# Five buffers of a gather ring join it at steps 46 and 156 instead of at step 256

### What does this kernel compute?

```python
def block(hb):                       # 128 tokens
    ...                              # product-key top-k: expert (128, 8, 16), weights g
    u = expert_u[expert]
    v = expert_v[expert]
    a = jax.nn.gelu(jnp.einsum('td,thkd->thk', hb, u), approximate=False)
    return jnp.einsum('thk,thkd->td', g * a, v)
```

### What does the change do?

The number of buffers in the ring is no longer taken from one bound. Each buffer has a step from which it may be taken: 0 for rows 0 to 10, 156 for rows 11 to 13, 46 for rows 14 and 15. The first gather into a new buffer waits for the fifth turn of the latent chunks (rows 14, 15) or for the last product of the latent attention (rows 11 to 13). From gather number 500 on the rule is as it was.

```diff
-ROWS, SMALL_ROWS = 16, 11
+ROWS = 16
+ROW_FREE_AT = (0,) * 11 + (156,) * 3 + (46,) * 2
...
         for i, gather in enumerate(gathers[0] + gathers[1]):
             kind, e = gather
-            n_rows = SMALL_ROWS if i < 2 * 256 - V_LATER else ROWS
-            r = min(range(n_rows), key=lambda r: (held_by[r][0], r))
+            tick = 10000 if i >= 500 else i if i < V_LATER else (i + V_LATER) // 2
+            r = min((r for r in range(ROWS) if tick >= ROW_FREE_AT[r]), key=lambda r: (held_by[r][0], r))
...
-                    elif r < SMALL_ROWS:
+                    elif r < 11:
                         wait_filled(pool, ("lp", 1))
+                    elif r < 14:
+                        pool.wait_ge(pv_done, 48)
                     else:
-                        pool.wait_ge(pv_done, 48)
+                        pool.wait_ge(turn_filled, QK_CHUNKS)
```

### Where does the old version spend its time?

The page is one execution under the profiler, slowest core; times in us unless marked ns, Lnnn a source line. Parts: engine busy times, 40 slices in busy tenths (PEclk is TensorE's granted clock), DMA queues, the critical chain, the costliest instruction groups (busy, mean ns, idle before and its releaser), DMA issues.

```text
span 2659.2 us, 24219 instructions
## 1 busy us (share of the span) xinstructions
PE 2252.0 (85%) x6987; PEld 1142.1 (43%) x6987; DVE 1640.3 (62%) x3973; ACT 653.3 (25%) x1694; POOL 1591.7 (60%) x1556
## 2 busy tenths in 40 slices
PE   7798699999898887988878987779948888877777
PEld 4577355555454443543223432244634433322222
DVE  3845866667667666656657666427586666666653
ACT  2241323333312221221213121124222121212111
POOL 0001466677777777777766777700057777767775
PEclk8889799999999999999999999989979999999999
DMA  6534799999999999999999999943479999999997
GB/s 246 219 143 160 260 406 385 365 377 400 338 390 409 409 410 410 401 411 410 410 410 379 410 409 409 409 144 129 157 248 397 409 410 410 410 409 406 408 402 307
DMA packets 240786, 932.80 MB, mean 351 GB/s; under 512 B 27406, under 2 KB 27790, under 8 KB 226574
## 3 DMA queue, kind: packets, MB, share of 16 engines
q0 software_dynamic: 222320, 810.30, 77.7%
q1 hardware_dynamic: 18336, 120.96, 11.8%
HBM read 930.07 MB, written 1.08 MB: 350 GB/s over the span
## 4 chain that ended last, share of the span: by engine, by line
PE 40%; DMA 33%; POOL 14%; issue 6%; DVE 4%; DVEq 1%; ACT 1%; SPq 0%; ACTq 0%; POOLq 0%
DMA arena<-in_peer_v,weights 29%; PE ps_o L788 21%; POOL arena L576 14%; DMA arena<-in_peer_u,weights 3%; PE w L809 3%; PE w L1603 2%; PE w L1582 1%; PE w L1591 1%; PE ps_o L1671 1%; PE ps_s L838 1%; PE w L1810 1%; PE ps_s L825 1%; PE w L762 1%; DVEq L1894 1%; DVE arena L1853 1%
## 5 line engine op out<-in xcount | busy, mean ns | idle before, releaser
L788 PE MATMUL ps_o<-arena,weights 128*128 128x512 f32 x3072 | 1512.3, 621 | 296.7 <-DMA arena<-in_peer_v,weights 245.5
L1053 DVE CUSTOM_DVE_ANT_0 arena<-arena,h 128x1024 f32<-128x1024 f32 x768 | 940.0, 1225 | 702.7 <-DMA arena<-in_peer_u,weights 697.0
L576 POOL DMA_INDIRECT arena<-in_peer_u,weights x768 | 778.6, 1014 | 427.0 <-issue 206.9
L788 PEld LDWEIGHTS ps_o<-arena,weights 128*128 128x128 f32 x3072 | 553.9, 194 | 1045.9 <-DMA arena<-in_peer_v,weights 543.7
L576 POOL DMA_INDIRECT arena<-in_peer_v,weights x768 | 806.0, 1050 | 288.7 <-issue 146.9
L612 ACT ACTIVATE weights<-ident,weights 128x128 f32<-128x128 f32 x768 | 243.7, 390 | 811.3 <-DVE weights L1061 734.1
L809 PE MATMUL w<-hT,weights 128*128 128x256 f32 (+1 forms) x768 | 174.0, 349 | 0.0
L809 PEld LDWEIGHTS w<-hT,weights 128*128 128x128 f32 x768 | 134.7, 192 | 90.9 <-issue 83.3
L604 ACT ACTIVATE weights<-weights 128x8 f32<-128x8 f32 x96 | 20.0, 209 | 578.0 <-DVE weights L1053 577.8
L556 POOL DMA_DIRECT2D mod<-in_keysT x2 | 1.1, 546 | 217.0 <-DVE h L1918 217.0
L604 ACT ACT_TABLE_LOAD x55 | 70.6, 1283 | 1.0
(11 more groups left out here) (225 smaller groups left out, 1884.4 us busy)
## 6 DMA issues: line engine op xcount, KB each, us to landing
weights<-in_peer_w_query SPq DMA_DIRECT2D x27, 1024.0 KB, 8.1
weights<-in_mod_rows_w SPq DMA_DIRECT2D x12, 1024.0 KB, 5.0
arena<-in_peer_u,weights POOLq DMA_INDIRECT x768, 10.4
arena<-in_peer_v,weights POOLq DMA_INDIRECT x768, 10.5
mod<-in_mod_strips_w SPq DMA_DIRECT2D x12, 1024.0 KB, 8.0
weights<-in_mod_last_w SPq DMA_DIRECT2D x12, 1024.0 KB, 4.8
weights<-in_even_w_in SPq DMA_DIRECT2D x10, 1024.0 KB, 5.1
weights<-in_mod_cols_w SPq DMA_DIRECT2D x8, 1024.0 KB, 11.8
```

Of the source, the lines that this page charges most:

```text
L576: pool.indirect_dma_start(rows[:, r, :], None, a["peer_u"] if kind == "u" else a["peer_v"], bass.IndirectOffsetOnAxis(ap=idx[:, s % IDX_BU ...
L788: mm = pe.matmul(ps_o[:, b * 512:(b + 1) * 512], diag[:, e % HALF, :], rows[:, r, b * 512:(b + 1) * 512], start=(e % 128 == 0), stop=(e % ...
L1053: dve.tensor_tensor_reduce(out=u, in0=u, in1=h[:, tile_of(s), :], scale=1.0, scalar=0.0, op0=ALU.mult, op1=ALU.add, accum_out=dots[:, half ...
```

### How long did it take before?

| | before |
|---|---|
| median of three runs | 2653.03 us (2652.42 to 2653.68) |
| profiled execution: its time, its span | 2661.37 us, 2659.2 us |
| TensorE matmul busy | 2252.0 us, 85% |
| VectorE busy | 1640.3 us, 62% |
| GpSimd busy | 1591.7 us, 60% |
| gathers (software queue) | 222320 packets, 810.30 MB |
| mean DMA rate | 351 GB/s |

### What was expected?

It took TensorE to bound the early latent stretch, then GpSimd's issuing of gathers, and the DMA at 410 GB/s from 930 us. Gains of about 2.6 and 2.6 to 6.5 us were taken as about 6: 2647 us, range 2639 to 2653.5.

### What happened to the run time?

The kernel needs nearly the same time, 0.2% less.

With the change the kernel takes 2650.13 us (median of 22 runs, 2642.26 to 2656.36). The kernel before, measured beside it, takes 2653.65 us (22 runs, 2648.81 to 2662.47). The ratio is 0.998, with a 95% interval of 0.9973 to 0.9988: 5.3 us less, and 3.2 to 7.2 us by the interval; the two medians alone are 3.5 us apart. The profiled execution of after took 2648.68 us, with a span of 2646.5 us. That of before lies 7.7 us above its kernel's median (2661.37 us), so the two traces are 12.7 us apart, and sizes read from the pair are too large. They tell where the time goes; the timed runs tell how much it is.

The account below looks back on a forecast made before the run.

Parts of the forecast that it names:

- The total: Whole kernel: about 6 us less, 2647 us; chance 0.53 of faster by over 0.2%.
- TensorE bounds the stretch up to 545 us: Latent attention: TensorE busy 65.00 of 65 us at 465 to 530 us; GpSimd's 26.8 us of waits mostly for it.
- About 2.6 us from a lead of two gathers: Right after 541 us, where the chain goes through issuing gathers: two buffers at about 1.3 us each give about 2.6 us.
- 2.6 to 6.5 us at the dip of 665 to 730 us: Dip to 337 GB/s, ending about where three more buffers join: two to five buffers give 2.6 to 6.5 us.
- Nothing to gain from 930 us on: From 930 us the DMA already runs at 410 GB/s with 11 buffers; a deeper ring adds nothing.
- what is gained stays: After the latent stretch, time once gained stays, since the DMA-bound steps simply start earlier.
- Earlier gathers might collide with weight chunks: Earlier gathers share the DMA with TensorE's weight chunks, causing gaps: about 2660 us; slower by over 0.2% had chance 0.08.
- the first waits for the new buffers: Gathers at 46 and 156: no new stall, since TensorE's 34th and 141st steps lie ahead of readers awaited anyway.

Follow-up runs that it names:

- Rows 14 and 15 alone: Against the kernel before, only rows 14 and 15 join early, at step 46; rows 11 to 13 still join at step 256: 2647.21 us, ratio 0.9969.
- rows 11 to 13 alone: Against the kernel before, only rows 11 to 13 join early, at step 156; rows 14 and 15 still at step 256: 2653.86 us, ratio 0.9994.
- nine buffers: Against the kernel before, the ring has 9 buffers instead of 11 until step 256: 2670.09 us, ratio 1.006.
- without the tile's end: Kernel before, TensorE's sums running on from step 127 to 128, VectorE's work on the finished tile covering 8 of 1024 columns: 2649.98 us, ratio 0.9986.
- halved dot products: Kernel before with its old ring, each dot product taken over 512 of 1024 elements: 2634.27 us, ratio 0.9927.

### Why was the prediction right about the sum and wrong about its terms?

The main cause, outright: at the end of the first token tile TensorE has to wait for VectorE (3.29 us in the trace of before), the 11 row buffers fill up, and GpSimd stops issuing gathers twice, for 2.04 and 4.00 us. Two more buffers let it issue on. Steps 127 to 160, which hold that end, then take 92.3 us instead of 101.2 in the traces, and the whole kernel 5.3 us less in the timed runs. Rows 14 and 15 alone give all of it (2647.21 us beside 2655.30, ratio 0.9969), rows 11 to 13 alone nothing measurable (ratio 0.9994). When the tile's end was left out, so that nothing stopped, the same steps took 92.0 us with the old ring and 91.5 with the new, and the new ring was worth 0.9 us of the whole (2649.06 beside 2649.98; with 12 runs each, some us more aren't excluded).

- **The total.** Forecast: about 6 us less, 2647 us. Measured: 2650.13 beside 2653.65, a ratio of 0.998, 5.3 us less. The size was right, but not the working behind it. The two terms add up to 5.2 to 9.1 us, and the choice of 6 within that was not derived; one term failed and the other stood on the wrong mechanism. That the sum came out is partly luck.
- **TensorE bounds the stretch up to 545 us, and GpSimd's waits there are waits for a slower consumer.** Right. Steps 48 to 80 take 97.0 us before and after, and even nine buffers only make it 98.3.
- **About 2.6 us from a lead of two gathers where the chain passes from TensorE to GpSimd, near 545 us.** This term failed: the limit doesn't change there. TensorE goes on setting the pace up to step 127, at about 685 us. From step 80 to 127 the kernel before took 135.3 us, in which TensorE was idle for 1.07, so no ring could have given back 2.6. The kernel after took 133.56 us without an idle moment. So did the one with the old ring and without the tile's end, which does the same work up to there, so that even these 1.8 us aren't shown to come from the buffers; with rows 14 and 15 alone the steps took 135.3. The chain ran through GpSimd because its gathers came just in time: it waited for TensorE for 2.4 us between 546 and 680 us and was issuing otherwise. With halved dot products its instructions fell from 1.10 to 1.13 us to 0.98 to 0.99, and the steps still took 133.56 us.
- **2.6 to 6.5 us at the dip of 665 to 730 us, from two to five buffers.** The place was right, the cause and the buffers were not. The rate rose from 337 to 364 GB/s. But the dip is the tile's end, not the mere end of the attention's load, and the three buffers that join at step 156 come behind it: in the run where only they joined early, GpSimd's stops of 3.85 and 3.99 us at 688 to 698 us were all there, and step 156's gather went out at 726 us. The term was counted as a lead, at 1.3 us a buffer. What two buffers save here is a stop that feeds on itself: gathers held back leave TensorE waiting for landings later (between 690 and 760 us its weight loads wait 12.6 us for v rows in before and 9.2 in after). In the traces steps 127 to 192 are 7.4 to 8.0 us shorter where rows 14 and 15 join early, which is more than the 2.6 us of a lead by two, and more than the timed 5.3 us; the profiled runs without them lie 7.7 and 4.1 us above their medians.
- **Nothing to gain from 930 us on, and what is gained stays.** Right: 410 GB/s in both, and steps 192 to 511 take 866.5 to 867.2 us in before, after and the runs with part of the change.
- **Earlier gathers might collide with weight chunks.** That did not happen: the stretch at 465 to 530 us kept TensorE busy 65.00 of 65 us. Nor did the first waits for the new buffers stall anything, as forecast: with the change the gathers of steps 46 and 156 follow the ones ahead of them within 0.31 us.

My own theories ahead of the experiments missed too. One put the gain at steps 46 to 86, where GpSimd waits longest; but TensorE sets the pace there, and no step got shorter. One had GpSimd's issuing set the pace at steps 86 to 146; up to 127 it is TensorE, and only behind the tile's end, where GpSimd issued without waiting for a buffer and TensorE was idle for 9.1 us, is it GpSimd. And leaving the tile's end out was to give 8 to 14 us: the trace shows 9.2 at steps 127 to 160, the timed runs 3.7 of the whole. Still open is why the timed runs show less than the traces (5.3 us for 8.8 with the change, 3.7 for 9.2 without the tile's end); only one execution of each kernel was traced. The kernel without the tile's end lacks VectorE's work on the tile too, so the stop and that work aren't told apart. Open too is how the 8.8 us that after's trace gains there divide among the stops avoided, the shorter instructions of GpSimd behind them (between 690 and 760 us they average 1.05 and 1.03 us with the change, 1.22 and 1.07 without it) and TensorE's clock.

### What carries over to other kernels?

The longest total of waits on a ring isn't where more buffers pay: there the consumer may simply be slower, and its own steps, timed in the trace, tell. Buffers pay where a consumer stops once and starts again, so look for the ends of tiles, where an accumulator is handed over, and see that the buffers join before that point. Where the issuer never waits for a buffer, no ring helps. Shorter instructions of the issuer help then only if the consumer is idle: behind the tile's end steps 127 to 160 took 86.5 us with halved dot products and 92.0 with whole ones and no stop, while steps 80 to 127, with TensorE always busy, took 133.56 with either. And an issuer that stands on the critical chain needn't be the limit: look at the consumer's idle time first.

### What did the runs show of the hardware?

A gather's instruction on GpSimd takes about 0.94 us, unless it begins while VectorE is in a dot product with both operands in SBUF; then it lasts until some 0.81 us behind that dot product, up to 2.00 us (in before 717 gathers begin in one, and 690 of them end 0.80 to 0.83 us behind it). From the timeline of before:

```profile
557.33 1.23 DVE L1053 CUSTOM_DVE_ANT_0 arena<-arena,h 128x1024 f32<-128x1024 f32 x1
557.63 1.75 POOL L576 DMA_INDIRECT arena<-in_peer_v,weights  x1 [0.31 <-issue]
559.54 1.23 DVE L1053 CUSTOM_DVE_ANT_0 arena<-arena,h 128x1024 f32<-128x1024 f32 x1 [0.97 <-DMA arena<-in_peer_u,weights]
559.68 1.90 POOL L576 DMA_INDIRECT arena<-in_peer_u,weights  x1 [0.30 <-issue]
561.89 0.93 POOL L576 DMA_INDIRECT arena<-in_peer_v,weights  x1 [0.30 <-issue]
562.05 1.23 DVE L1053 CUSTOM_DVE_ANT_0 arena<-arena,h 128x1024 f32<-128x1024 f32 x1 [1.27 <-DMA arena<-in_peer_u,weights]
```

The gathers at 557.63 and 559.68 us begin inside a dot product and take 1.75 and 1.90 us; that at 561.89 begins 0.16 us ahead of one and takes 0.93. The Trainium skill's page "SBUF — State Buffer", section "Who interferes with whom", says that a VectorE instruction with two SBUF inputs contends with a GpSimd instruction that reads SBUF, and its section "Summary: rules for kernel authors" that the second one to issue is then blocked until the first finishes. For a gather that begins inside a dot product the trace agrees (1.75 and 1.90 us for 0.94). For the other order it doesn't: 678 of the 768 dot products of this trace begin inside a gather, and they take 1.20 to 1.26 us, where all take 1.20 to 1.29; here the measurement decides. Shorter dot products for all of the kernel's 768 steps were worth 0.73%, more than three times the new ring; how much of that is due to the gathers and how much to VectorE's own shorter work isn't told apart.

TensorE's stop also costs it clock. Between 680 and 730 us, in the kernel before and in that without the tile's end:

```profile
680.00:730.00 50.00, 42.73 (x123) 20.00 (x121) 34.43 (x83) 17.64 (x37) 35.34 (x30) 0.90 0.88 317
```

```profile
680.00:730.00 50.00, 44.45 (x142) 21.79 (x141) 36.08 (x94) 20.85 (x46) 39.33 (x36) 1.00 1.00 381
```

The granted clock was 0.90 with the stop, with 0.50 between 695 and 700 us, which is 1.2 of 2.4 GHz, and 1.00 without it, and the four products right behind the stop took 3.75 us, where four took 1.94 us later in the same timeline (at 703.53 us).
